# Expert layers: token rows fetched by an indirect DMA in place of one-hot products

## The edit

The tokens' rows are stored to HBM as soon as they are made (four stores of 512 KB, issued by ACT). For each pair, TensorE multiplies the one-hot matrix by a table of 17 columns (the 16 probabilities and the number of the token), which gives for each of the 128 places its token's number and its gates. The number is copied to an index, and GpSimd issues an indirect DMA that fetches the 128 rows from HBM to `m.xr`. Eight turns by TensorE take the place of the 32 one-hot matmuls. The give matrix is made directly in its turned form: the number of the token in each column is compared with the number of the place and multiplied by the gate. The buffers of the rows, `m.ht`, join the ring of weights once the rows are stored, and the ring has 17 buffers.

```diff
-NRING = 15
+NRING = 17
...
-        self.pb = at.sb("probs" + L, [P, NT, NE])
+        self.known = at.sb("probs" + L, [P, NT, NE + 1])
+        self.pb = self.known[:, :, 0:NE]
...
-        self.pg = at.sb("give" + L, [P, NT, 2, CAP])
         self.pt = at.sb("give_t" + L, [P, T])
+        self.tok = at.sb("tokens" + L, [P, T])
+        self.xr = at.sb("rows" + L, [P, D])
+        self.place = k.nc.alloc_sbuf_tensor_at("place" + L, [P, 1], mybir.dt.uint32, offset=at.next)
+        at.next += 32
+        self.gate = at.sb("gate" + L, [P, 2, 2])
...
+        self.ring += [self.ht[:, 2 * n:2 * n + 2, :] for n in range(2)]
...
         if n >= NRING:
             k.nc.sync.wait_ge(*k.at(m.used(n - NRING)))
+        elif n >= NRING - 2:
+            for q in (2 * (n - NRING + 2), 2 * (n - NRING + 2) + 1):
+                k.nc.sync.wait_ge(*k.at(f"{m.name}.kept{q}"))
         unit_sync(k, m, n)
...
@@ route_scalar
+        s.dma_start(k.a[f"rows{m.layer}"][n * P:(n + 1) * P, :], m.ht[:, n, :]).then_inc(*k.up(f"{name}.rows{n}", f"{name}.kept{n}", 16))
...
@@ route_vector
-    k.vec(v.memset(m.pet[:, :], 1.0))
+    k.vec(v.memset(m.pt[:, :], 1.0))
...
+    k.vec(v.tensor_tensor_scan(m.tok[:, :], m.pt[:, :], m.pt[:, :], -1.0, ALU.mult, ALU.add))
+    for n in range(NT):
+        k.vec(v.tensor_copy(m.known[:, n, NE:NE + 1], k.con("dist", 384 - P * n, 1)))
     v.wait_ge(*k.at(f"{name}.probs"))
...
+def places_tensor(k, m, i):
+
+    t = k.nc.tensor
+    t.wait_ge(*k.at(f"{m.name}.pick{i}"))
+    for n in range(NT):
+        ins = k.mm(k.bank[7][:, 0:NE + 1], m.pm[:, n, :, :].rearrange("p e c -> p (e c)"), m.known[:, n, :], n == 0, n == NT - 1)
+    ins.then_inc(*k.up("tensor", f"{m.name}.found{i}"))
+
+
+def places_vector(k, m, i):
+
+    v, b, g = k.nc.vector, k.bank[7], m.gate[:, i % 2, :]
+    v.wait_ge(*k.at(f"{m.name}.found{i}"))
+    k.vec(v.tensor_copy(m.place[:, :], b[:, NE:NE + 1]), f"{m.name}.place{i}")
+    k.vec(v.tensor_copy(g[:, 0:1], b[:, NE:NE + 1]))
+    for e, r in enumerate(HALVES):
+        k.vec(v.tensor_copy(g[r, 1:2], b[r, 2 * i + e:2 * i + e + 1]), f"{m.name}.gate{i}" if e else None)
+
+
 def give_vector(k, m, i):
-    po = m.pb[:, :, 2 * i:2 * i + 2].unsqueeze(3).broadcast_to([P, NT, 2, CAP])
-    k.vec(k.nc.vector.tensor_tensor(m.pg[:, :, :, :], m.pm[:, :, :, :], po, ALU.mult), f"{m.name}.give{i}")
+    g = m.gate[:, i % 2, :]
+    k.vec(k.nc.vector.tensor_scalar(m.pt[:, :], m.tok[:, :], g[:, 0:1], g[:, 1:2], ALU.is_equal, ALU.mult), f"{m.name}.pt{i}")
+
+
+def rows_pool(k, m):
+
+    g = k.nc.gpsimd
+    for n in range(NT):
+        g.wait_ge(*k.at(f"{m.name}.kept{n}"))
+    for i in range(NPAIR):
+        g.wait_ge(*k.at(f"{m.name}.place{i}"))
+        if i:
+            g.wait_ge(*k.at(f"{m.name}.gather{i - 1}.1"))
+        g.indirect_dma_start(m.xr[:, :], None, k.a[f"rows{m.layer}"], bass.IndirectOffsetOnAxis(m.place[:, 0:1], 0)).then_inc(
+            *k.up(f"{m.name}.found_rows", f"{m.name}.xr{i}", 16))
 
 
 def gather_tensor(k, m, i, h):
 
     t, bank = k.nc.tensor, k.bank
-    t.wait_ge(*k.at(f"{m.name}.pick{i}"))
+    t.wait_ge(*k.at(f"{m.name}.xr{i}"))
+    t.wait_ge(*k.at(f"{m.name}.gate{i}"))
     for c in range(4 * h, 4 * h + 4):
-        for n in range(NT):
-            ins = k.mm(bank[6 + c // 4][:, (c % 4) * P:(c % 4 + 1) * P], m.ht[:, n, c * P:(c + 1) * P], m.pm[:, n, :, :],
-                       n == 0, n == NT - 1)
-        if c % 4 == 3:
-            ins.then_inc(*k.up("tensor", f"{m.name}.gather{i}.{c // 4}"))
+        ins = k.turn(bank[6 + h][:, (c % 4) * P:(c % 4 + 1) * P], m.xr[:, c * P:(c + 1) * P])
+    ins.then_inc(*k.up("tensor", f"{m.name}.gather{i}.{h}"))
...
@@ experts_tensor
     route_tensor(k, m)
+    places_tensor(k, m, 0)
     gather_tensor(k, m, 0, 0)
     gather_tensor(k, m, 0, 1)
     for i in range(NPAIR):
         t.wait_ge(*k.at(f"{m.name}.xs{i}.1"))
+        if i + 1 < NPAIR:
+            places_tensor(k, m, i + 1)
         up_tensor(k, m, i, 0)
         if i:
             scatter_tensor(k, m, i - 1)
-        t.wait_ge(*k.at(f"{m.name}.give{i}"))
-        for n in range(NT):
-            ins = k.turn(bank[7][:, n * P:(n + 1) * P], m.pg[:, n, :, :].rearrange("p e c -> p (e c)"))
-        ins.then_inc(*k.up("tensor", f"{m.name}.given{i}"))
         up_tensor(k, m, i, 1)
...
@@ experts_vector
     pick_vector(k, m, 0)
-    give_vector(k, m, 0)
+    places_vector(k, m, 0)
+    pick_vector(k, m, 1)
     for i in range(NPAIR):
         if i + 1 < NPAIR:
-            v.wait_ge(*k.at(f"{m.name}.gather{i}.1"))
-            pick_vector(k, m, i + 1)
+            places_vector(k, m, i + 1)
+        if i + 2 < NPAIR:
+            pick_vector(k, m, i + 2)
         up_vector(k, m, i, 0)
         if i:
             scatter_vector(k, m, i - 1)
-        if i + 1 < NPAIR:
-            v.wait_ge(*k.at(f"{m.name}.given{i}"))
-            give_vector(k, m, i + 1)
+        give_vector(k, m, i)
         up_vector(k, m, i, 1)
```

More of the change, by code:

```diff
@@ L1341, in __init__ @@
         self.layer, self.name = layer, f"e{layer}"
-        ring = at.sb("experts" + L, [P, NRING - 2, 2, FF])
+        ring = at.sb("experts" + L, [P, NRING - 4, 2, FF])
         self.ht = at.sb("h_tm" + L, [P, NT, D])
-        self.pb = at.sb("probs" + L, [P, NT, NE])
+        self.known = at.sb("probs" + L, [P, NT, NE + 1])
+        self.pb = self.known[:, :, 0:NE]
         self.sl = at.sb("slots" + L, [P, NT, NE])
-        self.pet = at.sb("probs_e" + L, [NE, T])
         self.wk = k.W[0:NE, 0, :, :].rearrange("p (s k) c -> p s (k c)", s=2)
@@ L1361, in __init__ @@
         self.xs = k.W[:, 1, :, :]
-        self.ring = [ring[:, n, :, :] for n in range(NRING - 2)]
+        self.ring = [ring[:, n, :, :] for n in range(NRING - 4)]
         self.ring += [k.H[:, 4 * n:4 * n + 4, :].rearrange("p (k c) t -> p k (c t)", k=2) for n in range(2)]
+        self.ring += [self.ht[:, 2 * n:2 * n + 2, :] for n in range(2)]
         self.hs = k.SQ
@@ L1495, in route_vector @@
     k.vec(v.tensor_scalar(wk[:, 1, :], wk[:, 0, :], -1.0, None, ALU.is_equal))
-    k.vec(v.tensor_tensor_scan(wk[:, 0, :], m.pet[:, :], wk[:, 1, :], 0.0, ALU.mult, ALU.add))
+    k.vec(v.tensor_tensor_scan(wk[:, 0, :], m.pt[0:NE, :], wk[:, 1, :], 0.0, ALU.mult, ALU.add))
     k.vec(v.tensor_tensor(wk[:, 0, :], wk[:, 0, :], wk[:, 1, :], ALU.mult), f"{name}.ranks")
@@ L1628, in experts_tensor @@
         if i + 1 < NPAIR:
-            t.wait_ge(*k.at(f"{m.name}.pt{i}"))
             gather_tensor(k, m, i + 1, 1)
@@ L1665, in experts_scalar @@
         up_scalar(k, m, i, 0)
-        s.wait_ge(*k.at(f"{m.name}.given{i}"))
-        k.act(s.copy(m.pt[:, :], k.bank[7][:, :]), f"{m.name}.pt{i}")
         up_scalar(k, m, i, 1)
@@ L3309, in build @@
     second_tensor(k, second)
+    for m in (experts0, experts1):
+        rows_pool(k, m)
     p, out = nc.sync, a["out"].rearrange("p (k t) -> p k t", k=KD)
@@ L3400, in program @@
         a["gates"] = nc.dram_tensor("merge_gates", (4 * KD, P, T), F32, kind="Internal").ap()
+        for layer in range(2):
+            a[f"rows{layer}"] = nc.dram_tensor(f"token_rows{layer}", (T, D), F32, kind="Internal").ap()
         a["out"] = nc.dram_tensor("out_0", (P, KD * T), F32, kind="ExternalOutput").ap()
```

## What the kernel has to compute

```python
def _ec_moe(h, router, w1, w3, w2):
    cap = EC_CAPACITY * n // N_EXPERTS          # 64
    probs = jax.nn.softmax(jnp.einsum('bnd,de->ben', h, router).astype(jnp.float32), axis=1)
    gates, idx = lax.top_k(probs, cap)
    xs = h[bidx, idx]
    a = jnp.einsum('becd,edf->becf', xs, w1)
    g = jnp.einsum('becd,edf->becf', xs, w3)
    y = jnp.einsum('becf,efd->becd', jax.nn.silu(a) * g, w2) * gates[..., None].astype(h.dtype)
    return jnp.zeros_like(h).at[bidx, idx].add(y)
```

## Baseline

| what | value |
|---|---|
| median of 3 runs | 2473.7 us |
| runs | 2473.7, 2473.74, 2468.04 us |
| profiled execution: span, first to last instruction | 2464.2 us |
| profiled execution: its own time | only the span is given; the runs are 3.8 to 9.5 us above it |
| PE busy | 2299.2 us (93%) |
| DVE busy | 944.2 us (38%) |
| ACT busy | 496.8 us (20%) |
| POOL busy | 0.2 us |
| DMA moved | 557.00 MB, mean 226 GB/s |
| mean granted TensorE clock | 0.981 |

### Its profile

The page is one execution under the profiler, slowest core; times in us unless marked ns, Lnnn a source line. Parts: engine busy times, 40 slices in busy tenths (PEclk is TensorE's granted clock), DMA queues, the critical chain, the costliest instruction groups (busy, mean ns, idle before and its releaser), DMA issues.

```text
span 2464.2 us, 30598 instructions
## 1 busy us (share of the span) xinstructions
PE 2299.2 (93%) x12972; PEld 1162.4 (47%) x12972; DVE 944.2 (38%) x1668; ACT 496.8 (20%) x885; POOL 0.2 (0%) x4
## 2 busy tenths in 40 slices
PE   6999999799999998988799999999999999999697
PEld 1354345444444443436444444436885447644445
DVE  4648653301111113675211111126762446323474
ACT  1357100211111112021211111111112321113501
POOL 0000000000000000000000000000000000000000
PEclk9999999899999999999899999999999999999899
DMA  7613425499999993661799999972221221122151
GB/s 279 225 35 103 154 94 189 196 422 421 421 421 421 421 421 149 229 245 56 305 421 421 420 422 422 420 295 86 86 101 53 78 70 37 41 83 73 52 188 69
DMA packets 97012, 557.00 MB, mean 226 GB/s; under 512 B 13577, under 2 KB 14089, under 8 KB 40363
## 3 DMA queue, kind: packets, MB, share of 16 engines
q1 hardware_dynamic: 90432, 538.77, 55.7%
q10 hardware_dynamic: 6444, 16.28, 1.7%
HBM read 544.53 MB, written 10.49 MB: 225 GB/s over the span
## 4 chain that ended last, share of the span: by engine, by line
PE 80%; DVE 13%; ACT 3%; DMA 3%; issue 1%; ACTq 0%; SPq 0%; DVEq 0%
PE bank L215 78%; DMA fast_w<-in_w_in 2%; PE bank L218 2%; DVE residual L1589 1%; DMA wmod<-in_w_mod 1%; DVE wring L1494 0%; DVE squares L1555 0%; DVE max L1493 0%; ACT scores_t L3042 0%; ACT squares L1549 0%; DVE fast_s L1955 0%; DVE fast_s L1954 0%; DVE fast_s L1956 0%; DVE fast_s L1953 0%; DVE residual L536 0%
## 5 line engine op out<-in xcount | busy, mean ns | idle before, releaser
L215 PE MATMUL bank<-normed,wring 128*128 128x512 f32 (+2 forms) x1392 | 580.5, 604 | 3.9 <-ACT normed L1766 2.1
L215 PE MATMUL bank<-experts,wring 128*64 128x512 f32 x1792 | 393.1, 593 | 4.2 <-ACT wring L1529 4.2
L215 PEld LDWEIGHTS bank<-normed,wring 128*128 128x128 f32 (+1 forms) x1392 | 229.5, 182 | 284.9 <-issue 277.4
L1555 DVE TENSOR_TENSOR squares<-squares,bank 128x512 f32<-128x512 f32 x32 | 22.0, 688 | 651.0 <-ACT squares L1549 651.0
L215 PEld LDWEIGHTS bank<-experts,wring 128*64 128x64 f32 x1792 | 127.2, 137 | 253.6 <-issue 249.1
L215 PE MATMUL bank<-experts,hs_t 128*64 128x512 f32 x896 | 209.4, 594 | 1.5 <-ACT hs_t L1570 1.5
L215 PE MATMUL bank<-give_t,y 128*128 128x512 f32 x256 | 128.6, 621 | 10.2 <-DVE residual L1589 5.9
L215 PEld LDWEIGHTS bank<-experts,hs_t 128*64 128x64 f32 x896 | 67.3, 137 | 123.3 <-issue 119.9
L215 PE MATMUL bank<-pick,h_tm 128*128 128x128 f32 x1024 | 122.2, 279 | 2.4 <-DVE pick L1506 2.4
L215 PEld LDWEIGHTS bank<-pick,h_tm 128*128 128x128 f32 x1024 | 119.5, 196 | 2.6 <-issue 2.6
L1589 DVE SCALAR_TENSOR_TENSOR residual<-bank,mods,residual 128x512 f32<-128x512 f32 x128 | 96.0, 750 | 56.9 <-PE bank L215 51.2
(11 more groups left out here) (568 smaller groups left out, 2403.3 us busy)
## 6 DMA issues: line engine op xcount, KB each, us to landing
experts<-in_exp_w SPq DMA_DIRECT2D x336, 1024.0 KB, 18.1
normed<-in_exp_w SPq DMA_DIRECT2D x48, 1024.0 KB, 18.8
wring<-in_w_in SPq DMA_DIRECT2D x52, 512.0 KB, 3.7
wmod<-in_w_mod SPq DMA_DIRECT2D x16, 1024.0 KB, 7.5
residual<-in_w_mod SPq DMA_DIRECT2D x16, 1024.0 KB, 5.8
cf_wmod<-in_w_mod SPq DMA_DIRECT2D x16, 1024.0 KB, 5.7
fast_w<-in_w_in SPq DMA_DIRECT2D x30, 512.0 KB, 4.2
wring<-in_cf_w SPq DMA_DIRECT2D x20, 512.0 KB, 3.5
```

The costliest lines, as they stand in the source:

```text
L215: return self.nc.tensor.matmul(out, lhsT, rhs, start=start, stop=stop, skip_group_check=True)
L1555: k.vec(v.tensor_tensor(m.hs[:, e, :], m.hs[:, e, :], k.bank[3 - 2 * e][:, :], ALU.mult), f"{m.name}.hs{i}.{e}")
```

## Expected

The prediction took the weight queue to become the bound once PE was relieved. Layer changes of +1.4 and +3.1 us plus a later start made +3.8 and +5.5, together +9.3 on the median 2473.7: 2483 us, range 2466 to 2497.

## Timing with the edit

Run time went up by 0.68%.

The changed kernel takes 2486.55 us (median of 4 runs, 2483.53 to 2487.75) against 2472.97 us for the kernel before in all its runs beside it. The ratio is 1.0068, interval 1.005 to 1.0085: slower by 12 to 21 us. The two medians by themselves differ by 13.6 us, which is 1.0055 and lies inside the interval. The prediction was 2483, slower.

What follows compares the result with a forecast made beforehand.

Steps and rivals of the forecast that it cites:

- The bound: Expert layers: PE can give back only 3.9 and 2.3 us before the weight stream binds.
- PE's pair: PE's work per pair of experts falls from 58.5 to 52.9 us; DVE and ACT edits cost nothing.
- The fetch on the queue: Seven of eight fetches per layer fall after the first up matmul, 1.35 us each, 9.4 us a layer.
- The two buffers: Weight units 15 and 16, issued before the first up matmul, save 5.0 us of stream per layer.
- The end of the stream to F: From the last weights in to the end of the last down matmul (F): 3.9 us.
- The start: Routing to the first up matmul (S) of each layer: S comes 2.4 us later, with a first fetch of 6 us.
- a share of 39.1%: Engine time q10 got beside the weight queue in window 10:20; used to put a 524 KB fetch at 3.2 us.
- The low clock: PE idles during the first fetch; first weight buffer released 0.9 us later, between nothing and 1.7 us.
- B: Rival, 14 fetches after the first up matmuls: they cost no queue time, 18.9 us back, 2464 us; chance 0.13.
- C: Rival, layer starts: row stores wait behind weights, 10 us later in layer 0, 2.5 in layer 1; 2495 us; chance 0.14.
- D: Rival, last down stage: waiting PE stays at 1.2 GHz, 8 us more per layer, 2499 us; chance 0.06.
- E: Rival: more of the start is hidden or the longer ring helps the stream, nothing measurable, 2474 us; chance 0.07.

Runs made afterwards that it cites:

- short gathers: Kernel before, gathers of pairs 1 to 7 made over one tile of tokens instead of four, nothing stored or fetched: 2459.46 us, ratio 0.9961.
- the weights held: Changed kernel with weight units 15 and 16 held until the layer's first fetch has landed: both layers 989.9 us against 992.4, one run.
- 15 buffers: Changed kernel with the rows' buffers left out of the weight ring, 15 buffers instead of 17: 2492.84 us, ratio 1.0088 to the kernel before.
- the kernel before with one fetch: Kernel before with rows stored and only pair 1 of each layer fetched by indirect DMA: 2466.45 us against 2467.92, ratio 0.9993.
- the busy PE: Changed kernel with eleven unread matmuls per layer while PE waits for the first fetch and its evictions: ratio 1.0049 to the kernel before.

## Afterwards

### Why the prediction was right, and where its steps missed

The direction and the mechanism were right: PE had little to give, the weight stream became the bound, and each fetch behind the release was paid by its bytes. That the time came out so near (2483 against 2486.55) is in part luck. The sum was 9.3 us. The layers show 17.7, the ratio 16.8 and the medians 13.6. Of the forecast 9.3 us, 4.8 were in the starts, where 15.0 were measured, and 4.5 in the rest of the layers, where 2.7 were. The range of 31 us was wide enough for both.

**The bound.** Right, and shown from both sides. The room was read from the trace as 3.9 and 2.3 us; short gathers gave 4.0 and 2.6 from the first issue on (4.0 and 1.2 from S on, with the slow release of layer 1). Removing and doubling the fetches moved the end by their bytes.

**PE's pair.** I had 52.9 us. The fetches of pairs 2, 3 and 4 go out 55.07 us apart while PE doesn't wait for weights (547.43, 602.50, 657.57). Between 547 and 657 PE waits twice 1.25 us for ACT's copy of the second hidden turn, which stands behind four evictions on ACT, and twice 0.6 us for DVE's product ahead of that turn. In the kernel before, gather matmuls stood in both places; it shows neither wait between 500 and 735. I had costed ACT and DVE at nothing; they were about 2 us a pair, on engines with time to spare. This cost no time in the end, since the queue binds.

**The fetch on the queue.** 1.35 us each was right, seven was wrong. The fetch of pair 1 fell into the empty queue, so six counted: from the first issue to the end of the stream 448.2 us in both layers (501.54 to about 949.7, 1224.62 to about 1672.8) against 449.5 and 451.2. The fetch that was free accounts for 1.35 us of each; the other 1.6 us of layer 1 are left open.

**The two buffers.** 5.0 us per layer forecast, 4.9 and 5.5 measured.

**The end of the stream to F.** 3.9 us forecast, about 4.5 and 4.2 by the last windows; from the landing of the last unit (950.44 and 1673.26) it is 3.8 in both layers.

**The start: the term that was mis-sized.** "S moves by +2.4 us" was 8.8 and 6.2 us. By its own terms, in layer 0: the fetch 9.0 us, not 6 (6.4 in layer 1); the places 1.88, not 1.1, at the low clock; copy to issue 1.0, not 0.3; the first four turns 1.1, not 0.8; and the places of pair 1, 1.8 us, were not in the sum at all, though the code has them ahead of the first up stage. The scan and copies made 0.8 us, where I had 0.9. One sign was also misplaced: 13.2 us from the start of the places to S counts the 0.9 us that lie ahead of the places; by the prediction's own terms it is 12.3. Measured were 18.9 and 16.2. The landing time of the fetches, forecast as 5 to 7 us, had a median of 8.6. The sharing that I took from a share of 39.1% was too kind: in 481:491 the fetch's queue got 12.8% of the engine time beside 87.7% for the weights. The rule of the Trainium skill ("DMA: Bandwidth & Descriptors", section "Queues, rings and completion order") that the engines take the queues in turn, a packet at a time, is borne out so far that fetch and weights moved side by side; how much goes in one turn no run here shows. The share by which I scaled the fetch was that of another mix of transfers. The fit of the Trainium skill (same title, section "Anatomy of one DMA — SWDGE (gpsimd) path") gives an estimate of 3.2 us for the fetch alone. From POOL's instruction to the first turn 4.7 us were measured with the weights held, and 4.5 with 15 buffers; by the DMA view the one fetch of the kernel before with one fetch took 4.4 in layer 0. The measurements decide.

**The low clock.** I took 0.9 us for the release; it was 1.74 (3.72 - 1.98), the upper bound that I had named. With the places and turns that also ran slowly it came to some 2.6 us per layer, the mean of the 5.2 us that the busy PE gained.

**The rivals.** B fell: 421 GB/s with the fetches in it, and a fetch costs 1.35 us. C came near: the last store lands at about 480.9 in layer 0, after the 480 that I had named as its sign, but the index is written at 481.1, so waiting for the stores cost nothing. Their bytes are another matter. In the kernel before, the ten units were in by about 479.3 (107 GB/s at 479:480, 0 at 480:482). With the two units held, where the routing begins 3.4 us later, they and the stores keep the engines full until about 489.5, and the fetch from 481.7 to 490.7 falls into that time. So the stores are a likely part of what the fetch of layer 0 took beyond 4.7 us; no run here leaves them out. D did not come: the granted clock is 1.00 in the last pair. E did not come either: the start was longer, and the longer ring gave the 5 us that were forecast.

### What to carry to other kernels

When two resources are both full, work out the slack of each before moving work from one to the other: here PE could give 6 us of 910 before the weight stream bound, and each fetch was then paid in full. A wait at the start of such a stream passes nearly one to one into its end. It is better costed from the instructions that stand on the path, at the granted clock of that stretch and with the transfers that are still under way.

### What the runs showed of the hardware

- An indirect DMA of 128 rows of 4 KB takes 0.94 us on POOL (1.2 to 1.4 for the first of a layer) and 4.5 to 4.7 us from issue to the first use with the engines free, 8.8 to 9.0 beside a full weight queue. On a full queue it takes 1.33 to 1.35 us from the other transfers, about 390 GB/s.
- In layer 0 the four stores of 512 KB, issued beside ten weight units, landed after 8.5 to 13.9 us, while the weight queue was still moving units; they did not wait for all of them.
- In layer 0 of the changed kernel the granted clock was 0.50 from 470 to 502 us, though PE was busy from 496 on. With eleven unread matmuls in the waits of each layer it was 0.99 at 485:486 and 1.00 at 495:500, the release came 1.98 us after S instead of 3.72, and the layers were 5.2 us shorter.
